# Two of four weight sums on GpSimd in a seven-product matmul kernel, and another signal ahead of silu

**Profile.** The page is one execution under the profiler, slowest core; times in us unless marked ns, Lnnn a source line. Parts: engine busy times, 40 slices in busy tenths (PEclk is TensorE's granted clock), DMA queues, the critical chain, the costliest instruction groups (busy, mean ns, idle before and its releaser), DMA issues.

```text
span 1967.8 us, 26364 instructions
## 1 busy us (share of the span) xinstructions
PE 1945.1 (99%) x9568; PEld 1620.2 (82%) x9568; DVE 1363.2 (69%) x1619; ACT 998.8 (51%) x1328; POOL 80.0 (4%) x125
## 2 busy tenths in 40 slices
PE   9999999999999999999999999999999999999998
PEld 7888888887888888888778878887777777888887
DVE  6595655556667664655757986768877787678777
ACT  6365444444564554444655564645444545445453
POOL 4000000001200000000300100000000000000000
PEclk9999999999999999999999999999999999999999
DMA  8674555665755444666555435655555555655654
GB/s 288 199 224 129 165 167 163 195 193 157 254 178 194 145 153 147 195 197 186 164 176 161 141 138 182 189 175 190 195 192 171 191 191 183 209 186 193 219 199 160
DMA packets 204538, 360.75 MB, mean 183 GB/s; under 512 B 13201, under 2 KB 53184, under 8 KB 204176
## 3 DMA queue, kind: packets, MB, share of 16 engines
q1 hardware_dynamic: 199792, 346.15, 54.8%
q0 software_dynamic: 4640, 13.20, 2.4%
HBM read 357.20 MB, written 2.10 MB: 183 GB/s over the span
## 4 chain that ended last, share of the span: by engine, by line
PE 90%; DVE 4%; ACT 2%; issue 2%; DVEq 1%; ACTq 1%; DMA 0%; SPq 0%
PE psum L757 21%; PE psum L759 20%; PE psum L758 20%; PE psum L764 6%; PE psum L766 3%; PE psum L1304 2%; PE psum L1305 2%; PE psum L1306 2%; DVE wl L722 2%; DVE x_mixes L2388 2%; PE psum L1550 1%; PE psum L873 1%; PE psum L1238 1%; PE psum L887 1%; PE psum L862 1%
## 5 line engine op out<-in xcount | busy, mean ns | idle before, releaser
L722 DVE TENSOR_TENSOR wl<-raw,wh 128x1024 fp32r<-128x1024 f32 (+2 forms) x595 | 692.9, 1191 | 354.8 <-ACT wh L714 342.9
L714 ACT ACTIVATE wh<-raw 128x1024 fp32r<-128x1024 f32 (+2 forms) x595 | 600.2, 1031 | 519.0 <-PE psum L759 340.8
L757 PE MATMUL psum<-wh,xs 128*128 128x512 f32 (+2 forms) x1440 | 561.5, 390 | 12.3 <-DVE wl L722 5.0
L759 PE MATMUL psum<-wh,xs 128*128 128x512 f32 (+2 forms) x1440 | 553.0, 384 | 0.0
L758 PE MATMUL psum<-wl,xs 128*128 128x512 f32 (+2 forms) x1440 | 552.8, 384 | 0.0
L757 PEld LDWEIGHTS psum<-wh,xs 128*128 128x128 f32 x1440 | 270.5, 188 | 75.4 <-DVE wl L722 9.2
L759 PEld LDWEIGHTS psum<-wh,xs 128*128 128x128 f32 x1440 | 270.5, 188 | 53.5
L758 PEld LDWEIGHTS psum<-wl,xs 128*128 128x128 f32 x1440 | 270.8, 188 | 50.5
L764 PE MATMUL psum<-xs,wh 128*128 128x512 f32 x512 | 181.4, 398 | 0.0
L766 PE MATMUL psum<-xs,wl 128*128 128x256 f32 x512 | 143.3, 280 | 0.0
L757 PE MATMUL psum<-wh,mh 128*128 128x512 f32 x360 | 141.6, 393 | 0.0
(11 more groups left out here) (485 smaller groups left out, 2234.0 us busy)
## 6 DMA issues: line engine op xcount, KB each, us to landing
raw<-in_w_in_dram SPq DMA_DIRECT2D x263, 512.0 KB, 4.5
raw<-in_w_out_dram SPq DMA_DIRECT2D x96, 512.0 KB, 3.8
raw<-in_w_gate_dram SPq DMA_DIRECT2D x88, 512.0 KB, 3.8
raw<-in_w_up_dram SPq DMA_DIRECT2D x88, 512.0 KB, 4.5
raw<-in_w_down_dram SPq DMA_DIRECT2D x80, 512.0 KB, 4.4
cmp_raw<-in_cmp_w_dram SPq DMA_DIRECT2D x16, 512.0 KB, 4.6
raw<-in_w_small_dram SPq DMA_DIRECT2D x16, 336.0 KB, 3.0
bias<-in_b_in_dram POOLq DMA_DIRECT2D x18, 256.0 KB, 4.2
```

The costliest lines, as they stand in the source:

```text
L714: act.activation(shaped(wh[:, n % SPLIT_SLOTS], unit)[:, 0:k, 0:unit.n], shaped(buffer, unit)[:, 0:k, 0:unit.n], ACT.Copy).then_inc(hi_don ...
L722: dve.tensor_tensor(out=shaped(wl[:, n % SPLIT_SLOTS], unit)[:, 0:k, 0:unit.n], in0=shaped(buffer, unit)[:, 0:k, 0:unit.n], in1=shaped(wh[ ...
L757: pe.matmul(o, ah_[:, kt, tok], hi_w, start=first, stop=False)
L759: ins = pe.matmul(o, al_[:, kt, tok], hi_w, start=False, stop=last)
```

**Starting point.**

- median of 3 runs: 1970.33 us (1969.72 to 1971.45)
- profiled execution, its own time: 1969.52 us
- its span: 1967.8 us
- TensorE matmuls (PE) busy: 1945.1 us, 99%
- VectorE (DVE) busy: 1363.2 us, 69%
- ScalarE (ACT) busy: 998.8 us, 51%
- GpSimd (POOL) busy: 80.0 us, 4%
- granted TensorE clock: 0.999 of full speed
- share of the chain that ended last: PE 90%, DVE 4%, ACT 2%, issue 2%

**Task.**

```python
h2 = _rms_norm(x, norm2_g[l])
x = x + (jax.nn.silu(h2 @ w_gate[l]) * (h2 @ w_up[l])) @ w_down[l]
```

**Patch.** GpSimd forms sums 2 and 3 of each pair, after VectorE has formed sums 0 and 1, and signals them by a semaphore of its own (more_summed). ScalarE's part 3 and the DMA queue's reload wait for that one. For silu, the semaphore of the gate sum is dropped; it waits for the signal that VectorE gives at the end of the middle, behind a drain.

```diff
         def summed_before(i, unit):
             if unit.operand == "x":
-                return (i - FIRST_SEVEN_STEP) * (2 * len(GATE_UP_SEVENS)) + 2 * unit.pair
-            return 2 * (N_SEVEN_STEPS * len(GATE_UP_SEVENS) + i * n_sevens + unit.pair)
+                return (i - FIRST_SEVEN_STEP) * len(GATE_UP_SEVENS) + unit.pair
+            return N_SEVEN_STEPS * len(GATE_UP_SEVENS) + i * n_sevens + unit.pair
...
             else:
-                act.wait_ge(s("weights_summed"), summed_before(i, unit) + unit.part - 1)
+                act.wait_ge(s("weights_summed" if unit.part == 2 else "more_summed"), summed_before(i, unit) + 1)
...
             dve.drain().then_inc(s("weights_summed"), 1)
-            dve.tensor_tensor(out=sums_[:, 2, :], in0=blocks[:, b22, :], in1=sums_[:, 0, :], op=ALU.subtract)
-            dve.drain()
-            dve.tensor_tensor(out=sums_[:, 3, :], in0=blocks[:, b21, :], in1=sums_[:, 2, :], op=ALU.subtract)
-            dve.drain().then_inc(s("weights_summed"), 1)
+
+        def sum_more_weights(pool, i, unit):
+            sums_ = sevens_of[unit.operand][4]
+            blocks = raw[:, :, :, :].rearrange("p s k n -> p (s k) n")
+            b11, b21, b12, b22 = (2 * (unit.raw % RAW_SLOTS - 1) + j for j in range(4))
+            pool.wait_ge(s("weights_summed"), summed_before(i, unit) + 1)
+            stand_alone(pool, "pool")
+            pool.tensor_tensor(out=sums_[:, 2, :], in0=blocks[:, b22, :], in1=sums_[:, 0, :], op=ALU.subtract)
+            pool.drain()
+            pool.tensor_tensor(out=sums_[:, 3, :], in0=blocks[:, b21, :], in1=sums_[:, 2, :], op=ALU.subtract)
+            pool.drain().then_inc(s("more_summed"), 1)
...
-                        sp.wait_ge(s("weights_summed"), summed_before(i, before) + 2)
+                        sp.wait_ge(s("more_summed"), summed_before(i, before) + 1)
...
             pool_norm(place, "second3")
+            def sum_step(i, plan):
+                for unit in plan.units:
+                    if unit.part == 1:
+                        sum_more_weights(pool, i, unit)
+            with pool.Fori(FIRST_SEVEN_STEP, LAST_SEVEN_STEP + 1) as i:
+                sum_step(i, GATE_UP)
+            for i in range(2):
+                sum_step(i, DOWN[i])
...
-            def gate_of_mixes(i):
-                act.wait_ge(s("gate_summed"), i)
+            def gate_of_mixes(pl):
+                act.wait_ge(dve_mid_done, pl.slots + 3)
...
-                act_mid(pl, 1, GATE_END, lambda: gate_of_mixes(i))
+                act_mid(pl, 1, GATE_END, lambda: gate_of_mixes(pl))
...
             def gate_sum():
                 dve.drain()
-                tt(x_mixes[:, 0:3:2, :], acc[0], x_mixes[:, 0:3:2, :], ALU.add).then_inc(s("gate_summed"), 1)
+                tt(x_mixes[:, 0:3:2, :], acc[0], x_mixes[:, 0:3:2, :], ALU.add)
```

**Predicted.** The prediction took TensorE, busy for 99% of the span, to bound the kernel. It added 1 us for silu's signal and 5.9 us of gate/up waits to 1970.3 us, giving 1977 us, range 1970.5 to 1990.

**Outcome.**

| | before | after |
|---|---|---|
| median | 1970.03 us (1969.42 to 1971.45, 4 runs) | 1994.32 us (1992.02 to 1995.78, 4 runs) |
| profiled execution, its span | 1967.8 us | 1994.0 us |
| DVE busy | 1363.2 us | 1331.3 us |
| POOL busy | 80.0 us | 173.7 us |

A forecast was written before the change was run, and what follows sets the result against it.

The forecast's parts named there:

- VectorE is not late where the sums are: Down stage and seams: taking 2 x 0.69 us off VectorE in each of 30 pairs lies off the path, no gain.
- The drained signal ahead of silu: Gate/up seams: silu waits for a signal behind a drain, 0.1 us, 9 times, about 1 us.
- GpSimd takes 1.3 us for a sum: GpSimd's sums in each pair: 1.3 us each, 0.3 us signals, 0.6 us lost against VectorE, 3.5 us.
- the late part 3 and the late reload of the buffers: Second pair of a gate/up step: TensorE waits about 0.65 us, 9 times, 5.9 us; reload 0.3 us late.
- The down stage has 3.6 us and just holds: Down stage: 3.6 us available for GpSimd's estimated 3.5 us, so no loss added there.
- The rival named in the prediction: VectorE's split of part 2 (1.23 us) shuts out GpSimd's second sum fully; both stages stall, near 1985 us; no separate chance.

**Why the prediction was wrong.**

GpSimd's two sums of a pair (sum 2 and 3) feed part 3, the last of the four parts that TensorE multiplies. The measured 24.3 us have one common cause: part 3 became ready too late. In the changed kernel's trace ScalarE started it 3.90 us after VectorE's own two sums had ended, where TensorE could bear about 3.1 us in a gate/up step and, by the prediction's figure, 3.6 us in the down stage. The forecast was 7 us slower, 1977 us, with 1990 us as the latest; the measured 1994.32 us lies outside.

- *VectorE is not late where the sums are, so taking work off it brings nothing.* Nothing speaks against it: VectorE's busy time fell by 32 us and every gate/up step with pairs got longer. No run takes work off VectorE and changes nothing else: with only sum 3 on GpSimd the kernel took 1968.63 us, no faster than before (ratio 0.9997), but VectorE's busy time had not fallen there (1364.0 us against 1363.2).
- *The drained signal ahead of silu costs 0.1 us in each of 9 steps, 1 us in all.* Not measurable: with this part of the change alone the kernel took 1970.05 us, ratio 1.0003 (0.9993 to 1.0012), and silu started 0.06 us behind the gate sum instead of 0.04.
- *GpSimd takes 1.3 us for a sum, and 3.5 us in all with 0.3 us of signals and 0.6 us lost against VectorE.* The 1.3 us were met (1.29 to 1.30 us), in part by luck, as they were chosen between loose bounds. Both other terms were too small. The signals took 0.51 us (0.21, 0.14 and 0.16), and the clash 0.8 us: sum 3 took 2.09 us where it fell together with VectorE's low half of part 2. That gives 3.90 us.
- *In the gate/up steps the late part 3 and the late reload of the buffers cost 0.65 us a step.* The size came out (6.28 us for eight steps against 5.9 for nine), but by luck. Half of it was charged to the reload, and with the reload freed of GpSimd the stalls of 1.0 us in these steps did not change. The lateness of part 3 alone made them, at 3.90 us instead of 3.5.
- *The down stage has 3.6 us and just holds.* This is the step that failed first, the term put at nothing. The estimate of 3.5 us stood 0.1 us from this bound, and the true 3.90 us lay beyond it. All 12 pairs there stalled, and the stage lost 12.55 us; about 2 of these were two waits where its first half ends, 0.74 and 1.30 us. Keeping VectorE's low half of part 2 away from GpSimd's sums, and nothing else, brought the kernel from 1994.32 to 1981.82 us; in the down stage's trace 3.4 us of loss were left. The rival named in the prediction, that VectorE shuts out the second sum in full and both stages stall, came close: both stalled, though sum 3 grew by 0.8 us and not by the full 1.23. Its 1985 us stand against 1987.79 us, measured without the first-use gap below.
- *Every pair was costed alone.* Four pairs of the down stage follow another pair after only two plain units. There a late part 3 delays the next pair's own sums, and TensorE waited 1.9 to 2.1 us each time instead of 0.5 to 1.1. A circle of work has a period, and it went from 10.2 us, TensorE's pace, to 12.06 us. Two things close the circle: the late reload of the buffers, and right behind it the order in which ScalarE and VectorE take the units. With the reload freed of GpSimd the period was still 11.46 us, and the kernel took 1992.44 us, 1.9 us less.
- *Missing altogether: a first use.* GpSimd stood 6.45 us between its very first subtraction and the next, and TensorE waited 4.73 us for it. TensorE then ran at a granted clock of 0.50 for some 5 us. With the first use moved ahead into idle time the kernel took 1987.79 us: 6.5 us of the 24.3.

So 6.5 us of the loss are the first use, and at least 12.5 us are the two engines in each other's way. With both removed the kernel took 1974.43 us, within 1 us of the sum of the two gains. The 4.6 us that are left there are stalls at part 2, which the test's own added wait holds back, so the clash may have cost more than 12.5 us. What two sums of 1.3 us in place of two of 0.69 us cost by their length alone stays open. In the gate/up steps it can be little: without the clash part 3 started 3.10 us after VectorE's sums, about what TensorE could bear.

The Trainium skill, "SBUF — State Buffer", in the section "SBUF: two separate sides", has VectorE and GpSimd share one pair of ports: an operation of VectorE with two operands in SBUF and one of GpSimd that reads SBUF shut each other out for their whole length. The trace agrees: the later of the two was longer by about what was left of the earlier when it was issued, by 0.79 us of 0.94 left for GpSimd's sum, and by 0.92 us of 1.07 left for VectorE's low half (2.15 us instead of 1.23). With the whole 1.23 us of VectorE's operation in place of 0.6 us the prediction's own sum is 1.3 + 1.3 + 0.3 + 1.23 = 4.1 us, an estimate beyond the 3.6 us of the down stage. The Trainium skill's "GPSIMD Engine Reference", section 3.1, has GpSimd's addition of two tensors 1.96 times as long as VectorE's at 2048 elements; here, for a subtraction at 512, it was 1.29 to 0.69, 1.87 times.

**What to carry to other kernels.**

Before work goes to an idle, slower engine, find how late its result may come at every place of use, the closest pair of uses above all, and take the longest case of the clash: if VectorE and GpSimd both read two operands from SBUF, add the other's whole operation. A margin of 0.1 us on an estimate of 3.5 us is no margin; here one sum on GpSimd, which fitted by 0.7 us, cost nothing, and two, which missed by some tenths, cost about 18 us beside the first use. Give a rarely used engine its first operation of a kind early, where nothing waits for it. When a test adds a wait, look where the stalls that are left stand: here they had moved from part 3 to part 2.

**What the runs showed of the hardware that was not expected.**

- The first subtraction with a drain on GpSimd was followed by 6.45 us in which nothing ran, once in every kernel with it: 1300 us into the changed kernel between two sums, and at 1255.7 us between two subtractions of one element when those came first. The Trainium skill, "GPSIMD Engine Reference", section 2.1, tells of a similar cost, about 6 us without an instruction in the profile, at the first call of freshly loaded code. That it is the same thing is an argument from the size; no run here shows it.
- A wait added to VectorE gained 12.5 us; taking 32 us of busy time off VectorE had gained nothing that shows.
- After a stall of 4.73 us TensorE had half its clock (0.50 granted, the level of 1.2 GHz) for some 5 us; after the stalls of 1 to 2 us of the same trace a matmul took 0.39 us again from the second one on.
